# Sample preparation on other engines, key pieces behind the turns, sample work over more merge units, x in four loads

## What was changed

The blanking of the query tile goes from VectorE to GpSimd, ahead of its last slab split; the mask's conversion and the spreading of the queries go from VectorE to ScalarE. On TensorE the masks and the first three key pieces come one turn later each, the last two and the new keys behind all turns; the weights' transpose, the values and the outputs' transpose of both passes move to later merge units, and VectorE's steps with them. ScalarE prepares three branch tiles in slot 89 and takes its exponentials behind the branch tiles; sample gates are loaded ahead of the high part of a unit, not behind it. x comes back in four loads of two tiles in place of two of four, the last three behind the reading of the gates of units 21 and 24; and GpSimd waits for VectorE's output-weight split before it splits the next slab.

```diff
@@ -734,8 +734,12 @@
             for s in range(S_UP + 3, S_UP + 6):
                 slab_behind(s, s % 3)
             sp.wait_ge(up_full, PU_UP + 2 * KT)
-            sp.dma_start(x[:, 0:4], x_kept[:, 0:4]).then_inc(x_back, 16)
-            sp.dma_start(x[:, 4:KT], x_kept[:, 4:KT]).then_inc(x_rest_back, 16)
+            sp.dma_start(x[:, 0:2], x_kept[:, 0:2]).then_inc(x_back, 16)
+            sp.wait_ge(sg_read, KT * NC - 3)
+            sp.dma_start(x[:, 2:4], x_kept[:, 2:4]).then_inc(x_rest_back, 16)
+            sp.wait_ge(sg_read, KT * NC)
+            for i in range(2):
+                sp.dma_start(x[:, 4 + 2 * i:6 + 2 * i], x_kept[:, 4 + 2 * i:6 + 2 * i]).then_inc(x_in[i], 16)
 
             sp.wait_ge(out_split, 2)
             for s in range(S_UP + 6, 3 * (-(-(S_UP + 6) // 3))):
@@ -799,9 +803,16 @@
             with pool.Fori(1, mixed) as i:
                 for j in range(3):
                     ring_split(i, j)
+            def sample_blank():
+
+                pool.wait_ge(head_done, TURNS * (H - 1))
+                pool.memset(sqb[:], 0.0).then_inc(sq_blank, 1)
+
             order = [(6 * (s - S_F - 6) - 7, s, None) for s in range(3 * mixed, S_OUT)]
             order += [(COMBINE_AT[n] - 2.5, None, n) for n in range(NBLK)]
             for _, s, n in sorted(order, key=lambda e: e[0]):
+                if s == S_OUT - 1:
+                    sample_blank()
                 if n is None:
                     ring_split(s // 3, s % 3)
                 else:
@@ -809,7 +820,7 @@
             for c in range(NC):
                 for i in range(6):
                     branch_low(c, i)
-            pool.wait_ge(slab_free, S_OUT + 1)
+            pool.wait_ge(out_split, 2)
             pool.sem_inc(hi_split, 1)
             pool.sem_inc(slab_ready, 1)
             ring_split(S_OUT // 3 + 1, 0)
@@ -1268,36 +1279,36 @@
 
             for n in range(SLOTS, SLOTS_END):
                 mixture_slot(n)
-                if n == SLOTS + 1:
+                if n == SLOTS + 2:
                     s_masks(0)
-                    s_piece(0, 0)
-                    s_piece(0, 1)
-                if SLOTS + 2 <= n <= SLOTS + 4:
-                    s_piece(0, n - SLOTS)
-                if n == SLOTS + 4:
-                    s_own(0)
-            s_turn(0)
-            s_values(0, 0, RING)
+                if SLOTS + 3 <= n <= SLOTS + 5:
+                    s_piece(0, n - SLOTS - 3)
+            for i in range(3, 5):
+                s_piece(0, i)
+            s_own(0)
 
             def between(n):
 
-                if n == 2:
+                if n == 1:
+                    s_turn(0)
+                if n == 3:
+                    s_values(0, 0, RING)
+                if n == 5:
                     s_values(0, RING, 9)
-                if n == 3:
-                    s_out_turn(0)
-                if n == 4:
                     s_masks(1)
                     for i in range(3):
                         s_piece(1, i)
                 if n == 7:
+                    s_out_turn(0)
+                if n == 8:
                     for i in range(3, 5):
                         s_piece(1, i)
                     s_own(1)
-                if n == 9:
+                if n == 10:
                     s_turn(1)
-                if n == 11:
+                if n == 12:
                     s_values(1, 0, 9)
-                if n == 12:
+                if n == 13:
                     s_out_turn(1)
 
             pe.wait_ge(slab_ready, S_UP + 3)
@@ -1596,6 +1607,23 @@
                 if u >= 2:
                     act.wait_ge(ov_full, u - 1)
                 act.activation(apt[u % 2][:], ps[:, 6, :], ACT.Copy).then_inc(pt_ready, 1)
+
+            def sample_mask():
+
+                act.wait_ge(s_mask, 16)
+                act.activation(rid[:], idb[0:SROW, 0:SROW].unsqueeze(1).to_broadcast([SROW, GROUP, SROW]), ACT.Copy)
+                act.activation(smb[:], smk[:], ACT.Copy).then_inc(smb_ready, 1)
+
+            def sample_queries():
+
+                act.wait_ge(s_queries, S_QUERIES)
+                act.wait_ge(sq_blank, 1)
+                for r in range(2):
+                    for p in range(2):
+                        h, rw = 2 * p + r, slice(64 * r, 64 * r + 64)
+                        ins = act.activation(sqb[rw, :, p, :, T * h:T * h + T],
+                                             sqs[rw, :, p, :].rearrange("d g (b t) -> d g b t", t=T), ACT.Copy)
+                ins.then_inc(sqb_ready, 1)
 
             def group_exps():
                 act.wait_ge(ocm_ready, 1)
@@ -1706,6 +1734,10 @@
                     else:
                         gate_unit((j - 6) // 2, j % 2, c)
                 mixture_slot(n)
+                if n == SLOTS - 2:
+                    sample_mask()
+                if n == SLOTS - 1:
+                    sample_queries()
             def load_branch(c, i):
                 a, w = CHUNKS[c]
                 n = 6 * c + i
@@ -1741,8 +1773,11 @@
                     act.wait_ge(hidden_stored, 16 * (H - 1))
                     for i in range(3):
                         load_branch(0, i)
-                    act.wait_ge(sqb_ready, 1)
                     load_sgate(0)
+                if n == SLOTS + 5:
+                    act.wait_ge(cs_stored, 16 * H)
+                    for i in range(3):
+                        branch_high(0, i)
 
             def s_exps(B):
 
@@ -1764,32 +1799,31 @@
 
             act.wait_ge(head_done, TURNS * H)
             act.dma_start(mix[H - 1], oT[3][:]).then_inc(hidden_stored, 16)
-            act.wait_ge(cs_stored, 16 * H)
-            for i in range(4):
-                branch_high(0, i)
+            branch_high(0, 3)
             load_branch(0, 4)
             load_branch(0, 5)
             load_sgate(1)
-            s_exps(0)
-            s_turned(0)
             act.wait_ge(hidden_stored, 16 * H)
             act.wait_ge(mx_ready, 4)
             for i in range(4, 6):
                 branch_high(0, i)
+            s_exps(0)
 
             for c, (a, w) in enumerate(CHUNKS):
                 for d in range(KT):
                     n = KT * c + d
+                    if n == 1:
+                        s_turned(0)
+                    act.wait_ge(sg_read, n + 1)
+                    if n + 2 < KT * NC:
+                        load_sgate(n + 2)
                     act.wait_ge(mg_ready, n + 1)
                     act.activation(h_hi[:, d, a:a + w], bank(2 * (d % 2) + 1, w), ACT.Copy).then_inc(mg_hid, 1)
-                    if n + 2 < KT * NC:
-                        act.wait_ge(sg_read, n + 1)
-                        load_sgate(n + 2)
+                    if c + 1 < NC and d <= (5 if c == 0 else 3):
+                        load_branch(c + 1, d)
                     if c + 1 < NC and 1 <= d <= (6 if c == 0 else 4):
-                        load_branch(c + 1, d - 1)
-                    if c + 1 < NC and 2 <= d and (c == 0 or d <= 5):
-                        branch_high(c + 1, d - 2)
-                    if n == 7:
+                        branch_high(c + 1, d - 1)
+                    if n == 8:
                         s_exps(1)
                     if n == 9:
                         s_turned(1)
@@ -2299,28 +2333,6 @@
                 mx = amx[:, u % 4, 0:nh] if nh == 2 else amx[:, u % 4, :].rearrange("p (r i) -> p i r", r=2)
                 out = md[:, g, blk, h0:h0 + nh, 1]
                 dve.tensor_copy(out if nh == 2 else out.rearrange("p (i r) -> p i r", r=2), mx).then_inc(o_ready, 1)
-
-            def sample_blank():
-
-                dve.wait_ge(head_done, TURNS * (H - 1))
-                dve.memset(sqb[:], 0.0)
-                dve.tensor_copy(rid[:], idb[0:SROW, 0:SROW].unsqueeze(1).to_broadcast([SROW, GROUP, SROW])).then_inc(sq_blank, 1)
-
-            def sample_mask():
-
-                dve.wait_ge(s_mask, 16)
-                dve.tensor_copy(smb[:], smk[:]).then_inc(smb_ready, 1)
-
-            def sample_queries():
-
-                dve.wait_ge(s_queries, S_QUERIES)
-                dve.wait_ge(sq_blank, 1)
-                for r in range(2):
-                    for p in range(2):
-                        h, rw = 2 * p + r, slice(64 * r, 64 * r + 64)
-                        ins = dve.tensor_copy(sqb[rw, :, p, :, T * h:T * h + T],
-                                              sqs[rw, :, p, :].rearrange("d g (b t) -> d g b t", t=T))
-                ins.then_inc(sqb_ready, 1)
 
             dve.wait_ge(att_const, 16)
             dve.wait_ge(idb_ready, 1)
@@ -2354,12 +2366,6 @@
                     group_weights()
                 if n == LSTM_SLOT + 5:
                     group_scales()
-                if n == SLOTS - 3:
-                    sample_blank()
-                if n == SLOTS - 2:
-                    sample_queries()
-                if n == SLOTS - 1:
-                    sample_mask()
 
 
             def s_max(B):
@@ -2386,7 +2392,7 @@
```

(6 more changed lines are left out.)

## What the kernel has to compute

```python
x = x + 0.5 * swiglu(rmsnorm(x, g_ffn1), w1_gate, w1_up, w1_down)
z = rmsnorm(x, g_mix) @ w_in
qm, km, vm, ig, fg, og, qa, ka, va, gm, ga = split(z)
# mLSTM branch: 4 heads of 128, chunkwise matrix memory, then a norm per head
hm, (C, n, m) = mlstm_scan(qm, km, vm, ig_log, lf, C0, n0, m0)
y_m = (headnorm(hm) * g_mhead * sigmoid(og)) @ w_up_m
# attention branch: 3 groups (window, dilation) of 4 heads of 64.
# prompt: banded attention inside the sequence; sample: 8 queries of each request
# against its cached keys and its own new ones
o, lse = dilated_attn_cached(qg, kg, vg, win_kv[g], window, dilation)
y_a = sum_g(softmax_g(lse) * o_g) @ w_up_a
merged = sigmoid(gm) * y_m + sigmoid(ga) * y_a
x = x + merged @ w_out
x = x + 0.5 * swiglu(rmsnorm(x, g_ffn2), w2_gate, w2_up, w2_down)
y = rmsnorm(x, g_final)
```

## The kernel as it stood

| | |
|---|---|
| median of three runs | 2693.71 us (2688.7 to 2695.31) |
| the profiled execution | 2689.8 us |
| its span | 2688.0 us |
| PE busy | 2576.1 us, 96% |
| DVE busy | 952.3 us, 35% |
| ACT busy | 438.2 us, 16% |
| POOL busy | 848.8 us, 32% |
| chain that ended last | PE 90%, DVE 5%, DMA 2%, ACT 1% |

### One profiled run, no edit

One profiled execution on the slowest core, in us unless ns is written; L12 is line 12 of the kernel. 1 busy time (PEld: TensorE's weight loads), 2 busy tenths in 40 slices (PEclk: granted clock), 3 DMA queues, 4 the chain that ended last, 5 costly groups with the idle time before them and its releaser, 6 DMA issues.

```text
span 2688.0 us, 39206 instructions
## 1 busy us (share of the span) xinstructions
PE 2576.1 (96%) x16165; PEld 2513.0 (93%) x16165; DVE 952.3 (35%) x1910; ACT 438.2 (16%) x945; POOL 848.8 (32%) x242
## 2 busy tenths in 40 slices
PE   7999999999997999999999996789999999999997
PEld 6999999999997999989999984689999999999997
DVE  5322222222248133422225453357422222222226
ACT  4100000000022000033343322112100000000003
POOL 3333333333313333322224341132333333333330
PEclk9999999999998999999999997899999999999999
DMA  4111111110102423723344438720101101111101
GB/s 147 52 43 47 47 47 47 47 47 31 47 32 78 157 72 97 167 78 114 104 156 139 163 133 283 260 93 32 44 36 47 47 35 44 47 47 47 47 0 67
DMA packets 115257, 219.39 MB, mean 82 GB/s; under 512 B 35196, under 2 KB 93364, under 8 KB 101972
## 3 DMA queue, kind: packets, MB, share of 16 engines
q1 hardware_dynamic: 64912, 175.64, 19.1%
q10 hardware_dynamic: 50244, 42.32, 5.0%
HBM read 172.04 MB, written 45.89 MB: 81 GB/s over the span
## 4 chain that ended last, share of the span: by engine, by line
PE 90%; DVE 5%; DMA 2%; ACT 1%; issue 1%; ACTq 0%; POOL 0%; SPq 0%; DVEq 0%; PEldq 0%
PE ps L884 19%; PE ps L885 19%; PE ps L886 19%; PE ps L836 10%; PE ps L837 9%; PE ps L838 9%; PE ps L1157 1%; PE ps L1135 1%; DVE h_lo L1874 1%; PE ps L1143 1%; DVE ssum L1845 1%; DMA sgate<-zgate 1%; DMA mxin<-mix 1%; DMA kq<-kc_in 1%; DVE rstd L1856 0%
## 5 line engine op out<-in xcount | busy, mean ns | idle before, releaser
L884 PE MATMUL ps<-h_hi,whi 128*128 128x384 f32 (+1 forms) x3072 | 1016.8, 331 | 11.9 <-DVE h_lo L1874 11.9
L885 PE MATMUL ps<-h_lo,whi 128*128 128x384 f32 (+1 forms) x3072 | 1007.8, 328 | 0.0
L886 PE MATMUL ps<-h_hi,wlo 128*128 128x384 f32 (+1 forms) x3072 | 1007.7, 328 | 0.0
L763 POOL TENSOR_TENSOR whi<-raw,con 128x2048 fp32r<-128x2048 f32 x97 | 350.8, 3617 | 1573.1 <-PEq L867 1504.8
L884 PEld LDWEIGHTS ps<-h_hi,whi 128*128 128x128 f32 x3072 | 579.2, 189 | 16.5 <-issue 10.6
L885 PEld LDWEIGHTS ps<-h_lo,whi 128*128 128x128 f32 x3072 | 579.1, 189 | 0.7 <-issue 0.2
L886 PEld LDWEIGHTS ps<-h_hi,wlo 128*128 128x128 f32 x3072 | 578.8, 188 | 0.0
L765 POOL TENSOR_TENSOR wlo<-raw,whi 128x2048 fp32r<-128x2048 f32 x97 | 449.0, 4629 | 7.6
L836 PE MATMUL ps<-act_hi,whi 128*128 128x384 f32 (+1 forms) x1056 | 346.2, 328 | 9.8 <-DVE x L1894 7.8
L1894 DVE SCALAR_TENSOR_TENSOR x<-ps,x 128x384 f32<-128x384 f32 (+1 forms) x528 | 281.8, 535 | 201.3 <-PE ps L838 199.8
L1903 DVE TENSOR_TENSOR ps<-silu,ps 128x384 f32<-128x384 f32 x132 | 71.3, 540 | 793.7 <-PE ps L886 555.8
(11 more groups left out here) (241 smaller groups left out, 2115.4 us busy)
## 6 DMA issues: line engine op xcount, KB each, us to landing
raw<-stream SPq DMA_DIRECT2D x99, 1024.0 KB, 4.8
vc<-vc_in SPq DMA_DIRECT2D x15, 512.0 KB, 9.0
zgate<-stage ACTq DMA_DIRECT2D x16, 384.0 KB, 2.5
kq<-kc_in SPq DMA_DIRECT2D x6, 1024.0 KB, 12.6
sgate<-zgate ACTq DMA_DIRECT2D x16, 384.0 KB, 4.5
zqko<-stage ACTq DMA_DIRECT2D x12, 384.0 KB, 2.5
x<-x_kept SPq DMA_DIRECT2D x2, 2176.0 KB, 15.3
va_out<-sva ACTq DMA_DIRECT2D x24, 130.0 KB, 1.8
```

The costliest lines, as they stand in the source:

```text
L763: pool.tensor_tensor(hi, raw[:, j, :], con[:, C_ONES:C_ONES + 1].to_broadcast([P, SLAB]), ALU.mult).then_inc(hi_split, 1)
L884: pe.matmul(out, w_hi, h_hi[:, k, a:a + w], start=(k == 0), stop=False)
L885: pe.matmul(out, w_hi, h_lo[:, k, a:a + w], start=False, stop=False)
L886: mm = pe.matmul(out, w_lo, h_hi[:, k, a:a + w], start=False, stop=(k == KT - 1))
```

## Timing with the edit

Change in run time: -1.1%.

The changed kernel takes 2663.04 us (median of four runs, 2661.5 to 2666.91); the kernel before took 2692.86 us (four runs, 2688.7 to 2695.31). The ratio is 0.9893, 95% interval 0.9877 to 0.9909: faster by 29.8 us, or 1.1%. The profiled execution took 2666.91 us, its span is 2665.1 us.

The account below looks back on a forecast made before the run. TensorE was taken to bound the kernel nearly everywhere, except between gate projections and output projection, where it idles. Gains of 9 + 8 + 1 to 2, about 18 us, off 2693.7 gave 2676 us, range 2659 to 2692.

Parts of the forecast that it names:

- 9 us at the start of the merge: Start of the merge: net gain of about 9 us, from earlier sample preparation and the turns ahead of the key pieces.
- 8 us at its end: End of the merge: holding back three quarters of x, over 3 MB, spares an 18.30 us sample-gate load about 8 us.
- 1 to 2 us of earlier gate loads: In the merge: later gate loads start a step earlier, a gain of 1 to 2 us.
- The turns queue behind these pieces on TensorE: Before the merge: the mLSTM's turns wait on TensorE behind the sample's key pieces, themselves waited for 6.1 us.
- another part of the 13.9 us: Start of the merge: branch tiles queue behind the turns, causing part of TensorE's 13.9 us of waits.
- the merge would start 15 to 18 us sooner: Start of the merge: preparation on ScalarE and GpSimd, with turns ahead of key pieces, brings it 15 to 18 us forward.
- about 7 us of sample values and transposes: Work formerly ahead of the merge, about 7 us, moves into it, leaving a net gain of about 9 us.
- GpSimd's later start would net nothing: First output weights: perhaps 1 us of a 5.2 us wait goes, but following slabs come about 1 us later.
- The feared path to a slower kernel: Merge and output units: crowded queues, late sample values, x and slabs bring stalls, 2703 us; chance of slower 0.06.

## Looking back

### Why the prediction was right in its direction and too small

The prediction was 2676 us, 18 us faster, in a range of 2659 to 2692. The change gave 29.8 us; the 2663 us lie in the range, 4 us above its lower end. The prediction was a sum of 9 us at the start of the merge, 8 us at its end, and 1 to 2 us of earlier gate loads.

The main cause of the outcome is that TensorE stands idle for 19 us less between the gate projections and the output projection, where it waited for a mask, for exponentials and for transfers that were asked for late or stood behind one another. In that stretch its idle time fell from 47.9 to 28.9 us with the same matmuls: the wait for the mask (7.7 us) and those for the keys (6.1 and more) are gone, that for the exponentials fell from 7.4 to 0.9, that for branch tiles behind the gate loads at merge unit 16 from 8.4 to 2.1. Its busy time fell by 8 us, with the mean granted clock up from 0.82 to 0.89.

The two profiled executions differ in the clock far ahead of the change. So times are counted from one event that the change leaves alone, the start of ScalarE's last gate sigmoid (1604.80 us before, 1610.29 us after). From there to the end the change took 28.4 us away, 25.7 of it by the last merge unit. Three parts of near equal size carry it, each shown by putting it back in the changed kernel:

- The start: with the sample's preparation on VectorE and the old order of turns and keys both put back, the last merge unit is 8.9 us later and the end 9.2. The preparation alone is 4.8 and 6.8 us of that: its copies take 8.6 us on VectorE beside GpSimd's slab split and 1.2 us on ScalarE, and the late mask holds back 12 us of SyncE's queue.
- The reload of x: with x in two loads, the last merge unit is 7.8 us later and the end 8.0, and one gate load takes 16.71 us again.
- The even spread of the sample's later steps: with them at their old places, the last merge unit is 6.4 us later and the end 7.0. About 2 of these come from where ScalarE makes the exponentials; with those put ahead of the last branch tiles, 4.1 and 5.0 us are left.

By the last merge unit that is 23.1 of the 25.7 us. The parts were put back one at a time, and no run put back all three, so the sum takes them as independent. The other 2.6 us are not assigned by any run. ScalarE's new order of branch tiles and gate loads stayed in every experiment, and so did what may be its trace: the wait for a branch tile at merge unit 8 is 5.48 us before, 1.00 in the changed kernel and 1.0 or less wherever a part was put back.

Behind the last merge unit the kernel before takes 919.8 us, and the changed one with its six variants 917.1 to 919.1. There GpSimd no longer starts on a slab while VectorE splits the first output weights, and those two operations take 2.36 us instead of 8.09 in all seven. What that gives the whole, 0.7 to 2.7 us, is hardly more than the seven differ among themselves, and no run isolated it.

Point by point:

- "The turns queue behind these pieces on TensorE", and putting them in front was to be much of the start's gain. On top of the early mask this step failed. With the order alone put back the kernel took 1055.1 us from the last gate sigmoid, against 1054.8: once the mask is early, the keys are there when TensorE comes to them. Only where the preparation is late is the order worth something, 2.4 to 4.1 us.
- The prediction put "another part of the 13.9 us", TensorE's waits for branch tiles, at the start of the merge, behind the turns. That was a misreading of a sum: 5.5 us of them stand at merge unit 8 and 8.4 at unit 16. At unit 0 the trace before has no such wait; the changed kernel has one, of 9.29 us.
- That the merge would start 15 to 18 us sooner was right in size: the last step of unit 0 is 17.6 us sooner, of which 15.1 are there by the last turn. But "about 7 us of sample values and transposes" had also left the place ahead of unit 0, and with them a wait of 7.4 us for the exponentials, which the prediction doesn't name. Against that, the branch tile is waited for now. So the size came out right in part by luck.
- That this moved work would be given back in the merge is the term that was mis-sized: 9 us net for what was 17.6 at unit 0, and 20.5 by unit 14. I had counted the moved work as if TensorE had been busy at its new places and had not waited at its old one. It waited at both (5.5 and 8.4 us in the merge). The spread, which by the prediction only moved work from one place to the other, paid 4 to 5 us.
- The 8 us for x, held out of a gate load's way, were right in mechanism and size: 8.0 us with x put back in two loads. The direct comparison of the two kernels gives 5.2 us between units 14 and 23 (25.7 - 20.5); the loads that stay collide with two gate loads, of 10.94 and 6.76 us. The estimate used 428 GB/s. The Trainium skill, "DMA: Bandwidth & Descriptors", section "Where 436 GB/s comes from", puts the ceiling of the ports to SBUF at about 436 GB/s and says that between HBM and SBUF a limit of about 358 binds. The trace, with its 428 in 10 us, is near the first and above the second, and the measurement decides.
- The 1 to 2 us for earlier gate loads were not isolated.
- That GpSimd's later start would net nothing is not refuted: the stretch behind the merge is 0.7 to 2.7 us shorter, and no run separates that from chance.
- The feared path to a slower kernel, the same bytes crowding the merge, was there in part: the branch tile's transfer took 11.85 us and is what starts the merge now. It limits the gain and does not reverse it.

### What to carry to other kernels

Before a price is put on work that moves, look whether the bounding engine waits where it goes and where it comes from: in a stage limited by transfers the moved work can be free. A row of waits is a sum over places; look up where each of them stands before it is given to one cause. Two remedies for one wait need not be worth their sum, as here; undo each alone and both together. And follow a small operation's semaphore into the DMA queue behind it: the mask's conversion, 0.75 us of work behind slow copies on an engine that was busy 35% of the time, held back transfers by 12 us.

### What the runs showed of the hardware

VectorE operations lasted to about the end of GpSimd operations, beyond what their size asks: four copies of 64x192 took 8.6 us beside a slab split and 1.2 us on ScalarE, and in the changed kernel one operation on 128x9 elements still takes 2.89 us, ending with the split:

```profile
1616.13 2.89 DVE L2242 SCALAR_TENSOR_TENSOR rden<-hn,ecm 128x9 f32<-128x9 f32 x1
1619.05 0.17 DVE L2243 TENSOR_TENSOR rden<-hn,rden 128x9 f32<-128x9 f32 x1
```

Its neighbour of the same size takes 0.17 us. In the same trace GpSimd's operation of 4.50 us began at 1614.48 us and so ended at 1618.98.

A gate load of 320 KB in ScalarE's queue took 16.71 us while three slabs and x, 7.5 MB in all, stood in SyncE's, issued 5.7 us or more ahead of it. In the kernel before such a load took 18.30 us though x was issued 1.9 us behind it (1728.15 and 1730.06 us). So in neither order did a queue of its own shield a small transfer from large ones.

From 1440 to 1460 us, in code that no kernel here alters, the mean granted clock was 1.00 in the profiles of the kernel before and of the one with both parts of the start put back, 0.68 in that of the changed kernel and 0.70 to 0.75 in the other five. In all eight TensorE had just waited 3.34 to 3.36 us for VectorE; after it the clock fell in six of the executions and not in two. Counting from a common event behind this stretch brought the tails of two kernels that differ in the order of turns and keys to within 0.3 us, where their spans differed by 2.8. The stretch behind the last merge unit, with the same work in all of them, still varied by 2.0 us over seven kernels.
